# Dilated scores one product later, c12 ahead of the weight sums, the gate's multiplication on GpSimd, and later tail splits in an encoder trunk of Strassen-Winograd products

## The diff under test

Five edits, none of which changes what is computed:

1. Steps 0 and 1 of the dilated scores go from behind p3 of their own pair to behind p1 of the next one (s1: pair 2, s2: pair 3), with the maximum that follows s2. The first dilated exponentials move from p1 to p6 of pair 3.
2. `v_turn 2,1` (the second half of the values of dilation 16) goes from behind p1 to behind p6 of pair 4, after `gate0`.
3. In p3's steps the sum c12 comes ahead of "mix s4" and "lo s2" instead of behind them.
4. The multiplication of the gate goes from DVE to POOL; DVE no longer waits for its own reciprocal.
5. The splits of groups 3, 4 and 5 move: 3 and 4 from behind the last pair's p3 into the tail (behind the first and the third `part`), 5 from there to behind `turn 1,1`.

```diff
@@ beside(r)
             "p4": [],
-            "p3": [("score", "s1", 0), ("score", "s1", 1)]},
-        2: {"p1": [],
+            "p3": []},
+        2: {"p1": [("score", "s1", 0), ("score", "s1", 1)],
             "p6": [("score", "s1", 2), ("score", "s1", 3), ("gather",)],
...
-            "p3": [("score", "s2", 0), ("score", "s2", 1), ("max", 1, 0)]},
-        3: {"p1": [("exp", 1, 0)],
-            "p6": [("score", "s2", 2), ("score", "s2", 3), ("max", 1, 1)],
+            "p3": []},
+        3: {"p1": [("score", "s2", 0), ("score", "s2", 1), ("max", 1, 0)],
+            "p6": [("score", "s2", 2), ("score", "s2", 3), ("exp", 1, 0), ("max", 1, 1)],
...
-        4: {"p1": [("v_turn", 2, 1), ("gate", 1), ("weights", 0)],
-            "p6": [("gate", 0), ("weights", 1)],
+        4: {"p1": [("gate", 1), ("weights", 0)],
+            "p6": [("gate", 0), ("v_turn", 2, 1), ("weights", 1)],
@@ pair_steps(r, order)
-        "p3": [("mix", w, "s4"), ("lo", w, "s2"), ("sum", r, "c12"), ("lo", w, "a12"), ("take", r, "c12")],
+        "p3": [("sum", r, "c12"), ("mix", w, "s4"), ("lo", w, "s2"), ("lo", w, "a12"), ("take", r, "c12")],
@@ last_pair()
-             "p4": [("fetch", 5), ("group", 2)], "p3": [("group", 3), ("group", 4)]}
+             "p4": [("fetch", 5), ("group", 2)], "p3": []}
@@ TAIL
-TAIL = [("late",), ("turn", 0, 0), ("turn", 0, 1), ("fetch", 6), ("part", 0, 0), ("part", 1, 0), ("weigh", 0, 0), ("turn", 0, 2),
-        ("part", 2, 0), ("group", 5), ("weigh", 0, 1), ("turn", 0, 3), ("part", 3, 0), ("weigh", 0, 2), ("turn", 1, 0),
-        ("part", 4, 0), ("weigh", 0, 3), ("gated", 0), ("own", 0), ("turn", 1, 1), ("part", 0, 1), ("part", 1, 1),
+TAIL = [("late",), ("turn", 0, 0), ("turn", 0, 1), ("fetch", 6), ("part", 0, 0), ("part", 1, 0), ("group", 3),
+        ("weigh", 0, 0), ("turn", 0, 2), ("part", 2, 0), ("group", 4), ("weigh", 0, 1), ("turn", 0, 3), ("part", 3, 0), ("weigh", 0, 2), ("turn", 1, 0),
+        ("part", 4, 0), ("weigh", 0, 3), ("gated", 0), ("own", 0), ("turn", 1, 1), ("group", 5), ("part", 0, 1), ("part", 1, 1),
@@ pool body
+                    elif s[0] == "gate":
+                        e, g = gate_e[:, s[1], :], gate[:, s[1], :]
+                        pool.wait_ge(chained, h * len(CHAIN) + CHAIN.index(f"gate{s[1]}b") + 1)
+                        pool.tensor_tensor(g, g, e, ALU.mult).then_inc(gate_ready, 1)
@@ dve gating(h, b)
                 chain(dve.tensor_scalar(e, e, 1.0, None, ALU.add), h, f"gate{b}a")
-                chain(dve.reciprocal(e, e), h, f"gate{b}b")
-                dve.tensor_tensor(g, g, e, ALU.mult).then_inc(gate_ready, 1)
+                dve.reciprocal(e, e).then_inc(chained, 1)
```

More of the change, by code:

```diff
@@ L838, in gating @@
             def gating(h, b):
-                e, g = gate_e[:, b, :], gate[:, b, :]
+                e = gate_e[:, b, :]
                 dve.wait_ge(gate_exp, h * 2 + 2 - b)
                 chain(dve.tensor_scalar(e, e, 1.0, None, ALU.add), h, f"gate{b}a")
-                chain(dve.reciprocal(e, e), h, f"gate{b}b")
-                dve.tensor_tensor(g, g, e, ALU.mult).then_inc(gate_ready, 1)
+                dve.reciprocal(e, e).then_inc(chained, 1)
             def edge_scores(rows, slot):
```

## The computation

```python
def dilated_mixer(h, w_in, w_out):
    proj = h @ w_in
    for g, (window, dil) in enumerate(A_GROUPS):      # (128,1) (512,4) (2048,16)
        q, k, v = ...                                  # 8 heads of 128 from proj
        o, lse = dilated_window_attention(q, k, v, slopes[g], window, dil)
    wts = softmax(stack(lses), axis=0)
    o = sum(wts[..., None] * stack(outs), axis=0)
    y = o.reshape(B, S, A_BRANCH) * silu(proj[..., -A_BRANCH:])
    return y @ w_out
x = x + y                                              # then layer B, then a norm
```

## Where the time went without the edit

| | |
|---|---|
| median of 3 runs | 1756.93 us (1756.77 to 1757.82) |
| the profiled execution | 1756.96 us, of it 1755.2 us span from the first to the last instruction |
| PE busy | 1633.2 us, 93% of the span |
| DVE, ACT, POOL busy | 76%, 49%, 29% |
| mean granted clock of TensorE | 0.986 |
| stage A | the first 1143 us; one head in the steady state takes 124.03 us (470.26 to 594.29) |

### Profiler output for the unedited kernel

The page is one execution under the profiler, slowest core; times in us unless marked ns, Lnnn a source line. Parts: engine busy times, 40 slices in busy tenths (PEclk is TensorE's granted clock), DMA queues, the critical chain, the costliest instruction groups (busy, mean ns, idle before and its releaser), DMA issues. The chain is left out here.

```text
span 1755.2 us, 26230 instructions
## 1 busy us (share of the span) xinstructions
PE 1633.2 (93%) x8288; PEld 1366.7 (78%) x8288; DVE 1335.5 (76%) x2353; ACT 859.4 (49%) x1791; POOL 501.2 (29%) x395
## 2 busy tenths in 40 slices
PE   3899999999999999999999979989998999999995
PEld 2777877877878878778778868879886788888884
DVE  5788688787787786786886872153897889888988
ACT  4435435444353353353454352132317877877775
POOL 5210110100100100100101122021216877777772
PEclk8999999999999999999999999989999999999998
DMA  4111111111111111111111161020100000000002
GB/s 149 39 46 48 55 61 49 36 63 45 58 44 48 54 60 36 49 59 60 50 45 49 49 227 49 1 92 27 64 1 22 28 27 27 27 27 24 3 13 114
DMA packets 39746, 88.97 MB, mean 51 GB/s; under 512 B 4592, under 2 KB 4720, under 8 KB 39408
## 3 DMA queue, kind: packets, MB, share of 16 engines
q1 hardware_dynamic: 39664, 88.04, 14.6%
HBM read 80.16 MB, written 7.86 MB: 50 GB/s over the span
## 5 line engine op out<-in xcount | busy, mean ns | idle before, releaser
L1068 PE MATMUL bankA<-hT_t,w_high 128*128 128x512 f32 x1280 | 402.6, 396 | 12.8 <-DVE part L828 10.8
L539 POOL TENSOR_TENSOR qk<-part,qk 128x512 fp32r<-128x512 f32 x72 | 102.0, 1417 | 838.9 <-ACT qk L659 838.9
L1068 PE MATMUL bankA<-hT_b,w_high 128*128 128x512 f32 x960 | 304.9, 399 | 18.5 <-DVE w_low L774 11.5
L1068 PEld LDWEIGHTS bankA<-hT_t,w_high 128*128 128x128 f32 x1280 | 233.6, 188 | 60.6 <-DVE part L828 10.5
L1068 PE MATMUL bankA<-hT_t,w_low 128*128 128x512 f32 x640 | 249.9, 390 | 0.0
L1068 PEld LDWEIGHTS bankA<-hT_b,w_high 128*128 128x128 f32 x960 | 175.1, 190 | 51.5 <-DVE w_low L774 16.8
L774 DVE TENSOR_TENSOR w_low<-w_low_raw,w_high 128x512 fp32r<-128x512 f32 x240 | 186.3, 794 | 30.1 <-ACT w_high L609 21.8
L1068 PE MATMUL bankA<-hT_b,w_low 128*128 128x512 f32 x480 | 188.5, 393 | 0.0
L609 ACT ACTIVATE w_high<-w_low_raw 128x512 fp32r<-128x512 f32 x240 | 143.1, 622 | 90.4 <-PE bankA L1068 60.9
L828 DVE TENSOR_TENSOR part<-bankA,part 128x512 f32<-128x512 f32 x176 | 120.7, 687 | 60.1 <-PE bankA L1068 59.8
L1068 PEld LDWEIGHTS bankA<-hT_t,w_low 128*128 128x128 f32 x640 | 120.2, 188 | 26.1
(11 more groups left out here) (257 smaller groups left out, 3645.5 us busy)
## 6 DMA issues: line engine op xcount, KB each, us to landing
w_low_raw<-a_w_in SPq DMA_DIRECT2D x120, 256.0 KB, 2.8
w_late<-a_w_in SPq DMA_DIRECT2D x40, 256.0 KB, 2.6
X<-x_prompt SPq DMA_DIRECT2D x8, 512.0 KB, 6.5
X<-x_sample SPq DMA_DIRECT2D x8, 512.0 KB, 7.5
bias<-alibi SPq DMA_DIRECT2D x8, 512.0 KB, 4.0
gateT<-b_w_gate SPq DMA_DIRECT2D x8, 512.0 KB, 4.0
raw_o<-b_w_out SPq DMA_DIRECT2D x16, 256.0 KB, 2.7
y_heads<-gate SPq DMA_DIRECT2D x14, 256.0 KB, 2.6
```

Of the source, the lines that this page charges most:

```text
L539: pool.tensor_tensor(lo, src, hi, ALU.subtract).then_inc(qk_lo, 1)
L1068: ins = pe.matmul(ps[:, :], weight(a, w)[:, k * P:(k + 1) * P], tokens(c, o, k), start=(fresh and i == 0), stop=(i == last), skip_group_ch ...
```

## On the chip

New time over old: 0.9895, so faster.

The kernel after takes 1738.78 us (median of 4 runs, 1737.27 to 1740.21), the kernel before 1756.97 (4 runs beside it). The ratio is 0.9895, with a 95% interval of 0.9878 to 0.9913: 18.2 us faster, where 21.5 were forecast (1735.5). That lies in the range. The profiled execution has a span of 1736.5 us (1755.2 before) at a mean granted clock of 0.984 (0.986). Lines of the code lie 3 or 4 further down in the kernel after: L1162 was L1159, L1071 was L1068, L1082 was L1079, L778 was L774.

The account below looks back on a forecast made before the run. PE, busy for 93% of the span, was taken as the bound, so only its pauses could be won: 8 heads x (1.1 + 0.3 + 0.85) = 18.0, and 3.5, make 21.5 us, so 1735.5; range 1726 to 1746.

Parts of the forecast that it names:

- Scores s1: First moved scores, pair 2: the pause for POOL goes, two small new waits may come; 1.1 us per head won.
- Scores s2: Second moved scores, pair 3: PE wins 1.1 us, but only 0.3 per head is handed on past DVE's chain.
- Pair 4: Pair 4 of each head: the pause stays under another name, p7 and p4 come earlier; 0.85 us per head won.
- move along: At `turn 0,1` of the next head: the pause of 1.12 us stays and shifts with the work before it.
- What is won comes from the gate: In pair 4: the order wins nothing; the gate's edit frees p7 1.21 us earlier and u3 0.5 earlier.
- the rule weighed there: Two-input elementwise work belongs on VectorE, GpSimd being about half as fast; by it edit 4 costs 9.3 us, time 1751.6.
- The tail: At `turn 0,1` after the last head: the low part of "late" starts earlier on DVE, winning 3.5 us.
- The order of c12: In p3's steps: c12 first makes POOL ask ahead of "lo s2", which starts 0.55 us longer after, without margin.
- The new waits eat s1 as well: Rival, chance 0.14: new waits at p6 and the bank take most of s1's 1.1 us; time 1744.3.
- The pauses simply vanish: Rival, chance 0.09: s2 keeps 1.1 us and pair 4 wins another 1.2 per head; 37.5 us in all, 1719.5.
- The signs: PE's waits: L1159 for L891 about 0.2, 16 times; "lo s2" some 1.7, eight times in pair 4; DVE store 8 or 9.
- sign of being wrong: The prediction is wrong if p6 of pairs 2 and 3 pauses over 0.5 us, or pair 4 shows no pauses.

Follow-up runs that it names:

- the run with s1 alone: The kernel after with the s2 half of edit 1 undone (s2 and its maximum behind p3 of pair 2, first exponentials in p1): 1741.3 us.
- the adds ahead: DVE's adds of the moved scores put ahead of the low parts of s3 and s1 instead of behind them; on the kernel after, 1733.9 us.
- the run with the adds ahead and c12 third: The kernel after with edit 3 undone and DVE's adds of the moved scores ahead of the low parts of s3 and s1: 1727.82 us.
- edit 1 with this one change: The kernel before with edit 1 and DVE's adds of the moved scores ahead of the low parts of s3 and s1, no other edit: 1739.03 us.
- pair 4 in another order: The kernel after with the 16 copies behind "lo a12", `gate1` behind p6, `gate0` behind p4, the last turned tile ahead of the sums: 1749.13 us.

## Review

### Why the prediction was right, point by point

- **The total.** 21.5 were forecast and 18.7 came on the span. By the pieces above: six heads won 11.55 instead of 13.5, the last head and the tail 5.5 instead of 5.75, everything before the first `turn 0,1` 1.6 instead of 2.25, with a stretch at a lower clock in it (last section). The mechanisms were right but for the place of c12, below; the terms for the scores were sized too large.
- **Scores s1.** 0.97 instead of 1.1. The two late things were the ones named: "lo s2" (no margin was foreseen; it is 0.09 late) and the bank (0.2 foreseen; 0.29 with its restart). The forecast had the second show as L1159 for L891 in the waits of PE; it is too short to be named there.
- **Scores s2.** PE wins the same 0.97 here and most of it is gone by pair 4. From p1 of pair 3 to p6 of pair 4 it is 26.53 now (485.18 to 511.71); from the same point to `v_turn 2,1`, which stood in p6's place, it was 26.71 (492.57 less the 1.25 of the pause, to 518.03). So 0.18 is handed on, forecast 0.3; the run with s1 alone gives 0.2 to 0.3.
- **Pair 4.** From that point to `turn 0,1` it is 24.00 (511.71 to 535.71) instead of 24.84 (518.03 to 542.87): 0.84, forecast 0.85. With the two before, 1.99 a head, of which 1.93 are seen from turn to turn. That the 0.84 is so near is partly luck. The forecast had the 0.85 won at p4 and kept; up to p4 it is 1.27 (518.03 to 531.55 before, 13.52; 511.71 to 523.96 after, 12.25), and 0.43 of it is lost again by `turn 0,1`, which was to "move along". The pause stays under another name at 1.72, p7's is gone, POOL's multiplication takes 1.30 and "lo a22" beside it 1.47, each about as foreseen (1.3 to 1.4 for the last). `turn 0,1` waits a little longer (1.31 for 1.12). But "What is won comes from the gate" was too narrow: the gate's edit alone wins 3 us, and 3.55 go if `v_turn 2,1` is put back. The working had counted the turned tile's low part (0.60) in the right place; the sentence gave it to the wrong edit. The start of p4, before and after:

```profile
531.55 0.62 PE L1068 MATMUL bankA<-hT_t,w_high 128*128 128x512 f32 x2
```

```profile
523.96 0.73 PE L1071 MATMUL bankA<-hT_t,w_high 128*128 128x512 f32 x2
```

As for the rule weighed there (the Trainium skill, page GPSIMD Engine Reference, section Engine selection), the rows agree on the speed, 1.30 for 0.69, but the edit alone made the kernel 3 us faster, not 9 us slower, since the longer time is covered.
- **The tail.** Forecast 3.5, measured 3.4 by the run without edit 5. (Group 3 stands behind the second `part`, as the diff shows, and not behind the first, as the list of edits says.)
- **The order of c12.** This step failed, though it did not move the sum. The prediction let edit 3 only cost something (POOL asks earlier, "lo s2" has no margin). In pair 4 that holds. But in pairs 2 and 3 edit 3 wins so much that it is worth 11.5 us in all. The forecast took from the trace of before that "lo s3" starts 1.43 after p1's end and did not ask what lets it: in that trace the pause and the scores stood between p3 and p1, so ACT had taken c12 by 472.82, when POOL starts on it, and p1 ended at 474.05. With the scores moved away, ACT is done in time only if c12 comes first. The value is nearly the same in the kernel after (1.39), and so the sum held, but by edit 3, which was said to do nothing for it. That is luck: by its working the forecast would have been nearly the same without edit 3, and that kernel takes 1750.25, outside the range.
- **The rivals.** "The new waits eat s1 as well" is what happens without edit 3 or the adds ahead (1750.25, and 1761.24 for edit 1 alone). "The pauses simply vanish" is what the run with the adds ahead and c12 third comes nearer to: 1727.8 for 1719.5, with 1.21 of pause left in pair 4.
- **The signs.** The waits came as named, but for those of the turned tiles: 9.5 in all with a longest of 1.4, where 8 or 9 with about 1 were named. Neither sign of being wrong came: p6 is 0.09 late in pairs 2 and 3, and pair 4 keeps its pause.

### What to carry to other kernels

A duration between two events in the trace ("starts 1.43 after") belongs to the queue that stood ahead of it: when a step is moved, rebuild that queue on each engine before the number is used again. When a moved step's consumers stand in an in-order queue behind something that waits for a third engine, move them ahead of it first; here edit 1 with this one change gave as much as the five edits together. And follow a new order past the stretch that it is made for, over the seam of a loop and into the last turn: the one of pair 4 took away every pause there and lost more behind it, where a long pause costs the clock too.

### What the runs showed of the hardware

In the rows shown, DVE was held up by POOL only where it reads both inputs from SBUF: "lo a22" took 1.47 beside POOL's 1.30 instead of 0.68, while u2, which reads a PSUM bank, took 0.63 beside the same instruction (517.03 and 517.20). The Trainium skill, page SBUF — State Buffer, section Who interferes with whom, says the same of an instruction with two SBUF inputs, and the trace agrees.

TensorE's granted clock falls after pauses, not always. In the first stretch of the program both kernels pause 2.06 and 2.3 us at the same matmuls, the kernel before at full clock behind them, the kernel after at 0.83. Two slices of the busy times, first of the kernel before, then of the kernel after, with the columns as above:

```profile
50.00:60.00 10.00, 7.94 (x50) 6.50 (x49) 5.80 (x10) 4.45 (x8) 1.22 (x1) 1.00 0.25 79
...
70.00:80.00 10.00, 8.06 (x40) 6.65 (x41) 7.13 (x11) 4.02 (x8) 2.57 (x2) 1.00 0.02 5
```

```profile
50.00:60.00 10.00, 7.94 (x41) 6.51 (x40) 5.07 (x8) 2.99 (x5) 1.35 (x2) 0.83 0.24 80
...
70.00:80.00 10.00, 8.54 (x36) 6.99 (x36) 7.14 (x11) 4.23 (x9) 3.07 (x2) 0.83 0.01 2
```

In the kernel after a row of two matmuls takes 1.20 there (at 54.86) instead of 0.71 (55.46 before): part of the stretch runs at the lower of the two levels (1.2 GHz). At the matmul behind the second of these pauses the kernel after, 0.65 us ahead at the first (53.69 for 54.34), stands 0.93 behind (71.46 for 70.53). That is 1.6 us which no edit accounts for: of the ten experiments three were at 1.00 in both slices (without edit 3, without s2's half, pair 4 in another order) and seven at 0.83, among them edit 4 alone, whose change comes only later, in pair 4. Each is one execution. Why the clock falls in the one and not in the other stays open.

In the run with pair 4 in another order DVE stood idle for some 2.2 us at every seam of the loop over the heads, put down to "issue", and nowhere else. In the kernel after it is idle for 1.28 at the same place (to 534.96), put down to ACT. What makes the difference stays open.
